# Mixed rows of x in two fp32r parts, the rank-16 gate weights beside the first value unit, and a changed tail

**Profiler page.** One profiled execution on the slowest core, in us unless ns is written; L12 is line 12 of the kernel. 1 busy time (PEld: TensorE's weight loads), 2 busy tenths in 40 slices (PEclk: granted clock), 3 DMA queues, 4 the chain that ended last, 5 costly groups with the idle time before them and its releaser, 6 DMA issues.

```text
span 347.1 us, 5945 instructions; the slowest of 8 cores (342.7 to 347.1 us)
## 1 busy us (share of the span) xinstructions
PE 232.7 (67%) x2303; PEld 154.9 (45%) x2303; DVE 200.1 (58%) x638; ACT 97.9 (28%) x198; POOL 103.5 (30%) x117
## 2 busy tenths in 40 slices
PE   7999999999999993752333632336543343835984
PEld 5888889998777681420000410002220010602753
DVE  2671465879114087458775568765478756556543
ACT  2665327515311134110411111410112311312224
POOL 5561000640000034432334433334432333432301
PEclk9999999999999997865555565555955555675999
DMA  7999999999994799999999999999999999999930
GB/s 193 308 317 315 270 294 317 321 315 268 332 343 158 198 319 335 330 325 347 332 335 340 338 336 333 302 317 330 333 338 329 340 314 342 328 342 331 325 120 15
DMA packets 17115, 104.34 MB, mean 301 GB/s; under 512 B 2240, under 2 KB 3392, under 8 KB 5824
## 3 DMA queue, kind: packets, MB, share of 16 engines
q0 software_dynamic: 9504, 67.11, 57.7%
q1 hardware_dynamic: 7584, 36.85, 33.9%
HBM read 103.70 MB, written 0.26 MB: 300 GB/s over the span
## 4 chain that ended last, share of the span: by engine, by line
PE 43%; DMA 31%; DVE 17%; ACT 5%; issue 3%; DVEq 0%; POOLq 0%; ACTq 0%
DMA expert_row<-uv,expert 29%; PE bank L574 10%; DVE expert_row L1380 7%; PE bank L539 5%; PE bank L648 4%; PE bank L838 4%; PE bank L833 4%; PE bank L519 3%; PE bank L507 2%; PE bank L508 2%; PE bank L509 2%; ACT gelu L1053 2%; DVE diag L1385 2%; DVE hit L1357 2%; DMA gains_x_t_first_weights<-first 2%
## 5 line engine op out<-in xcount | busy, mean ns | idle before, releaser
L833 PE MATMUL bank<-expert_row,diag 128*32 128x256 f32 x512 | 62.3, 573 | 105.3 <-DVE diag L1385 102.1
L480 POOL DMA_INDIRECT expert_row<-uv,expert x62 | 72.5, 1170 | 168.5 <-PE bank L833 113.6
L1380 DVE SCALAR_TENSOR_TENSOR expert_row<-expert_row,xf 128x1024 f32<-128x1024 f32 x64 | 78.3, 1223 | 38.2 <-DMA expert_row<-uv,expert 37.8
L833 PEld LDWEIGHTS bank<-expert_row,diag 128*32 128x32 f32 x512 | 14.2, 133 | 145.6 <-issue 145.4
L1053 ACT ACTIVATE gelu<-acts,h_rstd 128x1 f32<-128x1 f32 x64 | 18.8, 294 | 159.4 <-DVE expert_row L1380 159.3
L1385 DVE TENSOR_SCALAR diag<-dup,gelu,gate 128x32 f32<-128x32 f32 x64 | 22.1, 345 | 31.9 <-ACT gelu L1053 31.5
L539 PE MATMUL bank<-w_raw,h_gained_t 128*32 128x256 f32 (+1 forms) x512 | 25.9, 352 | 0.9 <-DVE h_gained_t L1273 0.5
L539 PEld LDWEIGHTS bank<-w_raw,h_gained_t 128*32 128x32 f32 x512 | 19.1, 120 | 6.3 <-issue 2.6
L507 PE MATMUL bank<-w_high,xg_t_high 128*128 128x256 f32 x64 | 18.4, 288 | 0.0
L508 PE MATMUL bank<-w_low,xg_t_high 128*128 128x256 f32 x64 | 18.1, 283 | 0.0
L509 PE MATMUL bank<-w_high,xg_t_low 128*128 128x256 f32 x64 | 18.1, 283 | 0.0
(11 more groups left out here) (251 smaller groups left out, 379.9 us busy)
## 6 DMA issues: line engine op xcount, KB each, us to landing
w_raw<-weights SPq DMA_DIRECT2D x25, 1024.0 KB, 14.0
x_t_first_weights<-first SPq DMA_DIRECT2D x7, 640.0 KB, 12.9
x_rows<-x SPq DMA_DIRECT2D x4, 512.0 KB, 20.2
w_ple<-w_ple SPq DMA_DIRECT2D x2, 512.0 KB, 13.0
keys_t<-keys_t SPq DMA_DIRECT2D x1, 1024.0 KB, 16.5
expert_row<-uv,expert POOLq DMA_INDIRECT x62
gains_x_t_first_weights<-first SPq DMA_DIRECT2D x1, 656.0 KB, 6.1
bias<-bias_near SPq DMA_DIRECT2D x1, 384.0 KB, 15.3
```

The source lines that it names most:

```text
L480: nc.gpsimd.indirect_dma_start(row[j % RING][:], None, ins["uv"], bass.IndirectOffsetOnAxis(ap=expert[:, j:j + 1], axis=0)).then_inc(s_row ...
L833: mm(acc[r // 2][quarter[q], 0:UC], diag[j % DIAGS][:], row[j % RING][:, D + q * UC:D + (q + 1) * UC], start=(j % SIDE_PAIRS == 0), stop=( ...
L1380: V_.scalar_tensor_tensor(out=u, in0=u, scalar=1.0, in1=XF[g][:], op0=ALU.mult, op1=ALU.mult, accum_out=acts[:, j:j + 1]).then_inc(s_dot, 1)
```

**Timings so far.**

- time, median of 3 runs: 349.32 us (348.4 to 349.46)
- the profiled execution: 348.82 us, span 347.1 us
- PE busy: 232.7 us, 67% of the span
- DVE, ACT, POOL busy: 200.1, 97.9, 103.5 us
- HBM read: 103.70 MB, of it 67.11 MB by gathers
- DMA share, 130 to 320 us: 0.99
- DMA share, 108.9 to 121 us: 0.51
- granted TensorE clock: 1.00 up to 126 us, 0.50 in 310 to 318 us, 1.00 in 324 to 344 us

**Computes.**

```python
hn = rms_norm(h, norm_mix[i])
proj = hn @ w_in[i]
gq, gk, gv, glr, gog, aq, ak, av = jnp.split(proj, SPLIT_POINTS, axis=-1)      # glr: 16 columns
o_gla = gla_group(gq, gk, gv, glr, gla_gate_w2[i], gla_gate_b[i], gla_head_norm[i], gog)
    # g = log_sigmoid(g_lr @ g_w2 + g_b) / 16, cumulated; scores from q, k and exp(cum); o = scores @ v
o_att = band_attention(aq, ak, av, rel_bias[i])          # 8 heads, bias, softmax
h = h + jnp.concatenate([o_gla, o_att], axis=-1) @ w_out[i]
h = h + peer_ffn(rms_norm(h, norm_ffn[i]), peer_wq[i], peer_subkeys[i], peer_u[i], peer_v[i])
    # 8 heads x 16 experts per token: gelu(u[e] . x) * gate, summed over v[e]
gate = jax.nn.sigmoid(rms_norm(h, norm_ple[i]) @ w_ple_gate[i])
h = h + (p[i] @ w_ple[i]) * gate
return rms_norm(h, final_norm)
```

**Modification.**

- The rank-16 product `glr`, before 16 matmuls of 512 columns, becomes 32 more columns (high and low part of the rank weights) in the 8 x 3 matmuls of each `rows(("av", 0, t))`, evicted with the values and turned by four transposes. All four `rows(("av", 0, t))` now stand before `gq`, and `z0`, `z1` behind `aq0`.
- `mix_x` multiplies in three fp32r products of high and low parts instead of one fp32 product. ScalarE and VectorE make the parts of x (4 tiles each) and of the scores.
- Weight units 8, 9, 14, 20 and `w_ple` are loaded later.
- Tail: the products of ones are 2 in each of 8 rounds (54 to 61), before 5 in each of 5 (57 to 61). `ple_norm(1)` stands before `gate(1, 0)`. Its root is `pow(-0.5)` on GpSimd in place of ScalarE's square root and VectorE's reciprocal, which leaves out two table loads of ScalarE on each side.

```diff
-KEPT, KEPT_EACH = 5, 5
+KEPT, KEPT_EACH = 8, 2
...
-            rows(("av", 0, 0), U_AV, 0)
-            pe.wait_ge(s_wr, 2)
-            pe.wait_ge(*ps.is_free("glr"))
-            for d in range(ND):
-                w = WR[:, d, :, :].rearrange("p c r -> p (c r)")
-                mm(ps.at("glr")[:], w, XH[:, d, :], start=(d == 0), stop=False)
-                last = mm(ps.at("glr")[:], w, XL[:, d, :], start=False, stop=(d == ND - 1))
-            last.then_inc(*ps.made("glr"))
+            for t in range(NT):
+                rows(("av", 0, t), U_AV, t)
             pe.wait_ge(s_xg, ND)
             halves("gq", U_GQ, XG)
-            rows(("av", 0, 1), U_AV, 1)
-
-            pe.wait_ge(s_gz, 2)
+            pe.wait_ge(*ps.is_free("glr"))
+            for t in range(NT):
+                pe.wait_ge(*ps.was_read(("av", 0, t)))
+                last = nc.tensor.transpose(ps.at("glr")[:, tok[t]], GLR[:, t].rearrange("p c r -> p (c r)"), ident[:])
+            last.then_inc(*ps.made("glr"))
+            halves("aq0", U_AQ[0], XG)
+
+            pe.wait_ge(*ps.was_read("glr"))
+            pe.wait_ge(s_gz, 1)
             pe.wait_ge(s_w2, 3)
             for m in range(NP):
                 pe.wait_ge(*ps.is_free(f"z{m}"))
                 mm(ps.at(f"z{m}")[:], W2[:, m * P:(m + 1) * P], GZ[:], start=True, stop=True).then_inc(*ps.made(f"z{m}"))
-            halves("aq0", U_AQ[0], XG)
...
                 for t in range(NT):
-                    last = mm(ps.at(("ax", d))[:, 0:UC], XR[t][:, d * P:(d + 1) * P], AT[:, :, t * CHUNK:(t + 1) * CHUNK],
-                              start=(t == 0), stop=(t == NT - 1))
+                    now = slice(t * CHUNK, (t + 1) * CHUNK)
+                    mm(o, XRH[t][:, block[d]], ATH[:, :, now], start=(t == 0), stop=False)
+                    mm(o, XRL[t][:, block[d]], ATH[:, :, now], start=False, stop=False)
+                    last = mm(o, XRH[t][:, block[d]], ATL[:, :, now], start=False, stop=(t == NT - 1))
                 last.then_inc(*ps.made(("ax", d)))
...
-                    if PAIRS - PARTED - KEPT <= j < PAIRS - PARTED:
+                    if PAIRS - 2 - KEPT <= j < PAIRS - 2:
                         for _ in range(KEPT_EACH):
                             mm(acc[0][:, UC:SEQ], ones[:, 0:P], ones[:, 0:UC], start=True, stop=True)
...
             summed_t(1)
+            ple_norm(1)
             gate(1, 0)
-            ple_norm(1)
             gate(1, 1)
...
+            def ple_rstd_of(g):
+                pool.wait_ge(s_dconst, 4)
+                pool.wait_ge(*ps.was_read(("ple_norm", g)))
+                nc.gpsimd.tensor_tensor(ple_rstd[:, g:g + 1], ple_mean[:, g:g + 1], minus_half[:], ALU.pow).then_inc(s_prstd, 1)
...
-            act.wait_ge(s_table, 2)
-            A(table_probe[:], eps[:], ACT.Sqrt).then_inc(s_table, 1)
             act.wait_ge(s_psq, 1)
             ple_square(1)
-            ple_root(1)
-            act.wait_ge(s_table, 3)
-            A(table_probe[:], eps[:], ACT.Tanh).then_inc(s_table, 1)
             for half in range(2):
                 ple_gate(1, half)
...
+            act.wait_ge(*ps.is_full("ak1"))
+            for t in range(NT):
+                A(XRH[t][:], XR[t][:], ACT.Copy).then_inc(s_xrh, 1)
...
+            def x_rows_low(t):
+                dve.wait_ge(s_xrh, t + 1)
+                V_.tensor_tensor(XRL[t][:], XR[t][:], XRH[t][:].bitcast(F32), ALU.subtract).then_inc(s_xrl, 1)
```

More of the change, by code:

```diff
@@ L74 @@
 SPLITS = (U_AV, U_AV + 1)
-RAWS = {0: (U_AV, 20), 1: (1, 12, LAST), 2: (3, 13), 3: (5, 14), 4: (8, 21), 5: (9, 22), 6: (U_GV, 25), 7: (U_AV + 1, 18),
+RAWS = {0: (U_AV, 8, 21), 1: (1, 12, LAST), 2: (3, 13), 3: (5, 9, 22), 4: (20,), "row5": (14,), 6: (U_GV, 25), 7: (U_AV + 1, 18),
         8: (19,), 9: (U_GV + 1, 26), 10: (23,), 11: (24,), "row1": (16,), "row2": (17,), "row3": (15,)}
@@ L184, in build @@
     KB = 1024
-    a = room(48)
+    a = room(49)
     XH, XL = at("xg_t_high", [P, ND, SEQ], a, F32R), at("xg_t_low", [P, ND, SEQ], a + 16 * KB, F32R)
@@ L201, in build @@
     HS, junk = at("h_final_squares", [P, UC], b + 14 * KB), at("squares_out", [P, UC], b + 15 * KB)
-    L, AT = at("log_part", [P, NP, SEQ], b + 12 * KB), at("gla_scores_t", [P, GLA_HEADS, NT * CHUNK], b + 12 * KB)
+    L, ATH = at("log_part", [P, NP, SEQ], b + 12 * KB), at("gla_scores_t_high", [P, GLA_HEADS, NT * CHUNK], b + 12 * KB, F32R)
     hit = at("hit", [P, FOUND, NCAND], b + 12 * KB)
     G = at("log_gates", [P, NP, SEQ], b + 16 * KB)
+    ATL = at("gla_scores_t_low", [P, GLA_HEADS, NT * CHUNK], b + 16 * KB, F32R)
     c = room(16)
@@ L210, in build @@
     mask = at("valid", [P, SEQ], c + 8 * KB)
-    GLR = at("glr_t", [P, SEQ], c + 10 * KB)
-    w_rank, WR = at("w_rank", [P, ND, RANK], c + 12 * KB), at("w_rank_split", [P, ND, P // RANK, RANK], c + 4 * KB, F32R)
+    GLR = at("glr_rows", [P, NT, P // (2 * RANK), 2 * RANK], c + 10 * KB)
+    w_rank = at("w_rank", [P, ND, RANK], c + 12 * KB)
     causal_f = at("causal_f", [P, CHUNK], c + 14 * KB)
@@ L225, in build @@
     XR = [at(f"x_rows{t}", [P, D], w_at + 8 * KB * (10 + t // 2) + t % 2 * 4 * KB) for t in range(NT)]
+    XRH = [at(f"x_rows_high{t}", [P, D], w_at + 8 * KB * (4 + t // 2) + t % 2 * 4 * KB, F32R) for t in range(NT)]
+    XRL = [at(f"x_rows_low{t}", [P, D], w_at + 8 * KB * (10 + t // 2) + t % 2 * 4 * KB, F32R) for t in range(NT)]
     place_at = {f"row{j}": a + 8 * KB * j for j in range(RING)} | {j: w_at + 8 * KB * j for j in range(SLOTS)}
     raw = {n: at(f"w_raw{n}", [P, ND, UC], place_at[place]) for n, place in PLACE.items()}
-    wh = {U_AV: at("w_high0", [P, ND, UC], a + 40 * KB, F32R), U_AV + 1: at("w_high1", [P, ND, UC], place_at[8], F32R)}
+    wh = {U_AV: at("w_high0_and_rank", [P, ND, UC + 2 * RANK], a + 40 * KB, F32R), U_AV + 1: at("w_high1", [P, ND, UC], place_at[8], F32R)}
     wl = {n: at(f"w_low{n}", [P, ND, UC], place_at[PLACE[n]], F32R) for n in wh}
@@ L231, in build @@
     XI = own("x_own_t", [P, ND, CHUNK])
-    causal = own("causal", [P, CHUNK], I32)
+    causal, AT = own("causal", [P, CHUNK], I32), own("gla_scores_t_last", [P, GLA_HEADS, CHUNK])
     eps = own("eps", [P, 1])
@@ L268, in build @@
     iota = own("iota", [P, NCAND])
-    table_probe, eps4 = own("table_probe", [P, 1]), own("eps4", [P, 1])
+    table_probe, minus_half = own("table_probe", [P, 1]), own("minus_half", [P, 1])
     own_ssq, own_rms, h_rstd = own("own_ssq", [P, SIDES]), own("own_rms", [P, SIDES]), own("h_rstd", [P, SIDES])
-    ple_ssq, ple_rms, ple_rstd = own("ple_ssq", [P, SIDES]), own("ple_rms", [P, SIDES]), own("ple_half_rstd", [P, SIDES])
+    ple_ssq, ple_mean, ple_rstd = own("ple_ssq", [P, SIDES]), own("ple_mean_square", [P, SIDES]), own("ple_half_rstd", [P, SIDES])
     sums, final = own("h_final_sums", [P, SIDES, 2]), own("final_rstd", [P, SIDES])
@@ L288, in build @@
     ps = Banks(nc, bank, dict.fromkeys(twice, 2) | dict.fromkeys(each, QUADS))
-    early = ["gk0", "gk1", "ak0", "ak1", "ak2", "ak3", "rb", ("av", 0, 0), "glr", "gq", ("av", 0, 1), "z0", "z1", "aq0", "gq_t",
-             ("av", 0, 2), "aq1", "aq0_t", "aq1_t", ("av", 0, 3), ("av", 1, 0), ("av", 1, 1), ("av", 1, 2), ("av", 1, 3), "gla_s0", "gla_s1"] + \
+    early = ["gk0", "gk1", "ak0", "ak1", "ak2", "ak3", "rb"] + [("av", 0, t) for t in range(NT)] + \
+        ["gq", "glr", "aq0", "z0", "z1", "gq_t", "aq1", "aq0_t", "aq1_t", ("av", 1, 0), ("av", 1, 1), ("av", 1, 2), ("av", 1, 3), "gla_s0", "gla_s1"] + \
         [("score", h) for h in range(HP)] + ["gla_o", "og0", "og1", ("ax", 0), None] + \
@@ L318, in build @@
         sem("att_normalised")
+    s_xrh, s_xrl, s_ath, s_at = sem("x_rows_high_made"), sem("x_rows_low_made"), sem("gla_scores_high"), sem("gla_scores_steps")
     s_sq, s_mt, s_rb = sem("gla_squared"), sem("gla_out_steps"), sem("rstd_rows_made")
@@ L379, in _ @@
             unit(U_AV + 1)
-            unit(8)
-            unit(9)
             unit(U_GV)
             unit(U_GV + 1)
-            sp.wait_ge(*ps.is_full("glr"))
             sp.wait_ge(s_xi, ND)
             sp.dma_start(BIAS[:, :, FAR:SEQ], ins["bias_near"]).then_inc(s_bias, 16)
+            sp.wait_ge(*ps.is_full(("av", 0, NT - 1)))
             sp.wait_ge(*ps.is_full("gq"))
@@ L391, in _ @@
             sp.wait_ge(*ps.is_full("aq1"))
[L392 to L397, removed]
+            unit(9)
+            unit(8)
             sp.wait_ge(*ps.is_full(("av", 1, NT - 1)))
@@ L403, in _ @@
             sp.dma_start(keys_t[:].rearrange("p u n -> p (u n)"), ins["keys_t"]).then_inc(s_keys, 16)
+            unit(14)
             sp.wait_ge(*ps.is_full("og0"))
@@ L408, in _ @@
             sp.wait_ge(*ps.is_full(("ax", ND - 1)))
+            unit(20)
             unit(23)
+            for k in range(KE):
+                sp.dma_start(w_emb[k][:], ins["w_ple"][:, k * D:(k + 1) * D]).then_inc(s_emb, 16)
             sp.wait_ge(*ps.is_full("wo0"))
@@ L474, in _ @@
                     pool.wait_ge(s_idx, j + 1 if j < 2 else j // FOUND * FOUND + FOUND)
```

(109 more changed lines are left out.)

10 lines of the change are left out of this document (1 added, 9 removed).

**Forecast.** TensorE was taken to bound up to 126 us, DMA gathers from 130 to 320 us, then a chain of small steps. First stage -1, tail gains -1.9, clock +0.9 sum to -2.0 us: 347.3 us, range 343.5 to 350.3.

**Outcome.** Run time went up by 1.0%.

The changed kernel took 352.35 us (352.05 to 352.66, four runs) against 348.86 us before, a ratio of 1.0103, 95% interval 1.0083 to 1.0123: slower by 3.6 us by the ratio (the two medians are 3.5 us apart), where 2 us less was forecast. On this chip some executions of any kernel are several per cent slower; the ratios leave them out and the medians given in this document do not, so the two can differ a little.

The account below looks back on a forecast made before the run.

Parts of the forecast that it names:

- a microsecond saved before the first gathers moves them all forward: Before the first gathers, TensorE is busy without a gap up to 126 us; time saved there brings all gathers forward.
- the first stage: Up to 126 us: TensorE loses 6.3 us of work, most turns into waits, and 1 us of gain is kept.
- VectorE's chain behind it: Behind the gate product: last attention-score operand ready near 78.5 us; TensorE, there at 75 us, waits 3.5 us.
- TensorE's work: First stage: without the rank product and with cheaper mixing blocks, TensorE loses 6.3 us of work.
- The part of the rank product: First stage: 16 matmuls, 3.7 us, go; wider value matmuls and four transposes give back about 1.2 us.
- The mixing: First stage: a block falls from 1.93 to 1.45 us as 12 fp32r matmuls, so 3.8 us go.
- The tail: After the gathers, a chain of small steps: gains of 1.9 us less a clock charge of 0.9 us.
- fewer products of ones: Last rounds: fillers held TensorE to 334.5 us, the last diagonal was there at 333.9; fewer give about 1 us.
- no table load: Tail: without the 1.28 us load before the tanh, the second half's gate product sets the end, gaining 0.9 us.
- the clock: Last gate: with 16 products instead of 25 it may start at 1.2 GHz; 0.9 us charged for an even chance.
- The strongest way to slower: Waits eat the whole first gain and the tail runs at the low clock, gate halves well over 1.95 us: 350.5 us.

**Why the prediction was wrong.**

**The main cause of the measured +3.6 us is that fewer bytes had been moved when the gathers began.** By 126 us the cores of the changed kernel had moved 34.7 MB each, those of the kernel before 36.2 MB; the DMA engines are full from 84 us to the last row, and at 332 GB/s the missing 1.4 MB is 4.3 us. The last sum of the rounds came at 337.5 us on the mean of the cores; in the kernel before with only the tail changed it came at 333.2 us, so the rest of the change is worth 4.3 us there too (one profiled execution each). Leaving one 1 MB load of query weights out made the changed kernel 2.2 us faster (ratio to the kernel before 1.0039 instead of 1.0103) and its last sum 3.4 us earlier, with the first gather issued at the same time, and did nothing for the kernel before (0.9987), which had 7 to 8 us of idle DMA time before its gathers to take a load up.

**The step that failed** is "a microsecond saved before the first gathers moves them all forward", from which 1 us of gain in the first stage was forecast. It looks at TensorE alone. It holds only while the loads have slack, and the change spent that slack: the high parts of x's rows take two 8 KB places that units 8 and 9 had, and other buffers were moved with them, so units 8, 9, 14, 20 and w_ple load later. The list of changes says so, and the prediction did not price it. The late loads alone, put into the kernel before with TensorE's program as it was, cost 0.47% (0.29 to 0.66), 1.6 us. The mean over the cores rose by 0.9 us of this, and the bytes missing at 126 us (0.3 MB, against a profile from another chip) account for as much; why the slowest core lost more is open.

**The rest** fits TensorE's lateness: the next five loads wait for the end of the second unit's value rows. The prediction moved the gate product behind all value rows and priced only VectorE's chain behind it: the last operand of the attention scores at 78.5 us and TensorE waiting 3.5 us for it. The operand was there at 77.5 us, and TensorE, late itself, never waited for it. The prediction overlooked ScalarE's order: the copy of aq1's product, 0.26 us long, sits behind the exponential and the logarithm of the gates, which had moved with the gate product. TensorE stood 3.8 us for it, then on the slowest core ran eight groups of three matmuls at 0.64 us in place of 0.36 us with a granted clock of 0.50, and the second unit's value rows ended near 79.1 us there, before at 76.1 (on the mean of the cores 78.0 and 75.4). With that copy moved ahead of the logarithm the value rows ended 3.5 us earlier on the mean, half of the missing bytes came back, the last sum came 1.9 us earlier and the mean of the cores fell by 1.4 us, though TensorE turned the queries no earlier. The time did not fall (ratio 1.0096): a new wait of 2.8 us for ScalarE's softmax and table loads kept the queries late, five of eight cores ran the last gate at the low clock, and the slowest core did not gain. How the remaining 2.0 us (3.6 less the 1.6 of the late loads) divide between lateness and what else the change does is left open; no run had the late loads undone in the changed kernel, as its places are all taken.

**TensorE's work** was forecast to shrink by 6.3 us. The part of the rank product was sized well: its 3.7 us went, and the wider value matmuls (three every 0.37 us in place of 0.36, 32 times) and the transposes (0.6 us) gave back about 1.0 us where 1.2 was forecast. The mixing was not: the twelve matmuls of a block took 1.62 us and not 1.45, the first of them alone 0.3, so a block with its value product fell from 2.51 to 2.21 us, 0.3 us where 0.48 was forecast, and eight of them by 2.4 us where 3.8 was. The queries, forecast 1 us earlier, came 1.3 us later on the mean of the cores, 1.7 us between the slowest.

**The tail** was forecast at -1.0 us net (-1.0 for fewer products of ones, -0.9 for no table load, +0.9 for the clock). Alone in the kernel before it measured 0.9995 (0.9968 to 1.0021). The two gains were there: the last sum came 1.0 us earlier, and from the last sum to the output it was 7.8 us in place of 8.9 where the gate ran at 2.4 GHz, -1.1 us for the forecast -0.9. The term that was mis-sized is the clock: in one and the same execution it fell on some cores and not on others, four of eight in the changed kernel and in the tail alone, five and seven of eight in two variants, and with the old products in the changed kernel still one. A core on which it fell took 9.1 to 9.5 us, up to 10.6 in two runs, so 1.3 us and more above 7.8. The slowest of eight counts, so a price at an even chance was too low.

**The strongest way to slower** in the prediction was that waits eat the first gain and the tail runs at the low clock, 350.5 us. Both came, but the loads that come too late were not in it, and it was 2 us short.

The Trainium skill (ScalarE: Activation LUTs, "What ACT_TABLE_LOAD costs") gives about 2.66 us for a switch to another set, a load of 1283 ns and a drain. The trace agrees on the load, 1.28 us; the exponential starts 0.02 us behind it (59.74 + 1.28, then 61.04), so the two table loads in front of the copy of aq1's product cost 2.6 us here, where an estimate by the Trainium skill's figure for a switch gives 5.3.

**What to carry to other kernels.**

Where a long stretch is limited by DMA, count the bytes moved before it: idle DMA time while loads are still to come moves the end by nearly its length (here 4.3 us of missing bytes and a last sum 3.4 us later, with 1.0 us gained elsewhere), and a TensorE saving can be worth nothing if it takes a buffer from a load or delays the event that a load waits for. When an operation is moved on one engine, follow every in-order queue that it drags along; a 0.26 us copy behind a chain of table loads stopped TensorE for 3.8 us. A gain that each of eight cores gets by chance is no gain when the slowest counts.

**What the runs showed of the hardware.**

On the slowest core of the changed kernel a stop of TensorE of 3.8 us was followed by 5.1 us at 1.2 GHz (value matmuls every 0.21 us up to 70.4 us, every 0.12 us behind it), so it cost 2.2 us more than its length. The same stop, in the same execution, cost less on five of the cores: from its end to the end of the value rows they took 13.3 us, the other three 14.2 to 14.4. In the last rounds each core ran 4 records of ones (1.13 us at 2.4 GHz) behind each pair, about 3 us apart. The granted clock of core 1 fell (0.69 in 330 to 335 us, 0.63 in 335 to 340) and was 1.00 in its last gate; that of core 2 was 1.00 from 320 to 340 us and fell in the last gate (0.66 in 340 to 345). GpSimd's power of a 128 x 1 tile took 0.56 us.
